# First two expert quads gathered from x with scaled slot matrices, 23 weight places, interleaved last projection chunks

**Profiler page.** The page is one execution under the profiler, slowest core; times in us unless marked ns, Lnnn a source line. Parts: engine busy times, 40 slices in busy tenths (PEclk is TensorE's granted clock), DMA queues, the critical chain, the costliest instruction groups (busy, mean ns, idle before and its releaser), DMA issues.

```text
span 1702.2 us, 24081 instructions
## 1 busy us (share of the span) xinstructions
PE 1551.7 (91%) x9334; PEld 1033.1 (61%) x9334; DVE 745.3 (44%) x1269; ACT 435.9 (26%) x608; POOL 52.3 (3%) x72
## 2 busy tenths in 40 slices
PE   9999999999997787878899999999999978787885
PEld 9888888788543243423487888888874434233332
DVE  5565656543442222323373757556434423232234
ACT  6344443443100000000254434344420000000002
POOL 0010100100000000000012100000000000000000
PEclk9999999999999887888999999999999978888898
DMA  7745555587999999999964465566799999999998
GB/s 261 221 150 174 171 172 179 216 296 308 420 426 430 430 431 431 431 432 428 407 212 151 155 221 172 172 234 217 267 384 422 429 430 431 431 431 432 431 426 318
DMA packets 149794, 543.87 MB, mean 320 GB/s; under 512 B 15600, under 2 KB 60832, under 8 KB 121952
## 3 DMA queue, kind: packets, MB, share of 16 engines
q1 hardware_dynamic: 140384, 542.16, 80.8%
q10 hardware_dynamic: 9040, 0.49, 0.3%
q0 software_dynamic: 304, 0.31, 0.1%
HBM read 540.83 MB, written 2.10 MB: 319 GB/s over the span
## 4 chain that ended last, share of the span: by engine, by line
PE 69%; DMA 24%; DVE 2%; SPq 2%; ACT 2%; issue 1%; DVEq 0%; ACTq 0%; POOLq 0%
PE psum_G L886 32%; DMA all_places<-in_moe_w 24%; PE psum_S L886 22%; PE psum_A L886 9%; PE psum_T L886 5%; SPq L663 2%; DVE w_lo L494 1%; ACT w_hi L490 1%; ACT arena L1516 0%; DVE h L2469 0%; PE psum_A L893 0%; DVE x L2172 0%; PE psum_T L1146 0%; PE psum_T L893 0%; SPq L613 0%
## 5 line engine op out<-in xcount | busy, mean ns | idle before, releaser
L494 DVE TENSOR_TENSOR w_lo<-ring,w_hi 128x2048 fp32r<-128x2048 f32 x125 | 286.8, 2298 | 263.5 <-ACT w_hi L490 262.3
L886 PE MATMUL psum_A<-all_places,arena 128*32 128x512 f32 x1984 | 268.8, 671 | 64.5 <-DMA all_places<-in_moe_w 61.6
L490 ACT CAST w_hi<-ring 128x2048 fp32r<-128x2048 f32 x126 | 240.2, 1908 | 228.8 <-PE psum_G L886 143.6
L886 PE MATMUL psum_G<-all_places,arena 128*32 128x512 f32 (+1 forms) x1056 | 135.8, 658 | 60.7 <-DMA all_places<-in_moe_w 58.4
L2352 DVE TENSOR_TENSOR x<-x,psum_S 128x512 f32<-128x512 f32 (+1 forms) x132 | 88.4, 671 | 225.3 <-PE psum_S L886 225.3
L886 PEld LDWEIGHTS psum_A<-all_places,arena 128*32 128x32 f32 x1984 | 59.6, 117 | 204.0 <-issue 175.2
L886 PE MATMUL psum_G<-w_hi,xT_pair 128*128 128x512 f32 x512 | 161.2, 391 | 0.0
L2179 DVE COPY arena<-psum_A 128x512 f32<-128x512 f32 x54 | 37.3, 691 | 240.5 <-PE psum_A L886 234.9
L886 PE MATMUL psum_G<-xT_pair,w_hi 128*128 128x512 f32 (+1 forms) x448 | 139.7, 370 | 1.5 <-DVE w_lo L501 1.0
L886 PE MATMUL psum_S<-xT_pair,w_hi 128*128 128x512 f32 (+1 forms) x448 | 139.2, 369 | 0.0
L886 PE MATMUL psum_S<-arena 128*128 128x512 f32 (+1 forms) x264 | 125.6, 604 | 3.3 <-ACT arena L1771 2.8
(11 more groups left out here) (259 smaller groups left out, 1930.6 us busy)
## 6 DMA issues: line engine op xcount, KB each, us to landing
all_places<-in_moe_w SPq DMA_DIRECT2D x120, 2048.0 KB, 23.7
all_places<-in_moe_w SPq DMA_DIRECT2D x144, 1024.0 KB, 13.2
ring<-in_ml_w_in SPq DMA_DIRECT2D x48, 1024.0 KB, 5.2
ring<-in_sb_w_in SPq DMA_DIRECT2D x47, 1024.0 KB, 5.1
ring<-in_sb_w_out SPq DMA_DIRECT2D x16, 1024.0 KB, 5.0
ring<-in_ml_w_out SPq DMA_DIRECT2D x16, 1024.0 KB, 5.1
x<-in_x SPq DMA_DIRECT2D x4, 512.0 KB, 7.9
out_x<-h SPq DMA_DIRECT2D x3, 512.0 KB, 2.6
```

Source lines behind the costliest of these rows:

```text
L490: act.copy(w_hi[:, slot_place(j), :], ring[:, slot_place(j), :]).then_inc(hi_made, 1)
L494: dve.tensor_tensor(w_lo[:, slot_place(j), :], ring[:, slot_place(j), :], w_hi[:, slot_place(j), :].bitcast(F32), ALU.subtract).then_inc(l ...
L886: return pe.matmul(dst, lhsT, rhs, start=start, stop=stop, skip_group_check=True)
```

**Old kernel.**

| | us |
|---|---|
| median of three runs | 1706.37 (1704.92 to 1708.35) |
| the profiled execution's own time | 1703.9 |
| its span in the profile | 1702.2 |
| PE busy | 1551.7 (91%) |
| DVE busy | 745.3 (44%) |
| ACT busy | 435.9 (26%) |
| expert weight loads (DMA) in the chain that ended last | 24% of the span |
| HBM read | 540.83 MB |

**Task.**

```python
x = x + mixer(rmsnorm(x, norm_mix[i]))          # ends in the projection o @ w_out
h = rmsnorm(x, norm_ffn[i])                     # x * rsqrt(mean(x*x) + eps) * norm_ffn
g_logits, e_logits = h @ w_group + b_group, h @ w_expert + b_expert
# top-1 group of 4, top-2 of its 8 experts, softmax weights -> gates (256, 32)
hid = silu(einsum('td,edf->tef', h, w1)) * einsum('td,edf->tef', h, w3)   # d=2048, f=256
x = x + einsum('tef,efd->td', hid * gates[..., None], w2)
```

**Modification.** The slot matrices of quads 0 and 1 are multiplied by the rows' rstd, and these two quads gather from x itself, at a stride of 16 elements (`xv`); the unscaled slots are made again (`slots_made`) before they are multiplied by the gates. The normalised rows are still written, for the quads from 2 on: parts 2 and 3 before quad 0's gated slots, parts 0 and 1 inside quad 0. Memory of the first half of `h_rows` becomes a 23rd place, used once in each layer, for load 2 of quad 0. The last two column chunks of the output projection are interleaved, so that the inner quarters 2 and 3 have all been read after block 11, and loads 0 and 15 are issued then. Places and issue points of some loads are moved with it.

```diff
-AT_ATTENDED = {10: 21, 11: 1, 12: 2, 13: 3, 14: 5}
+AT_ATTENDED = {10: 21, 11: 1, 12: 9, 13: 22, 14: 5}
-PLACES = 22
-FIRST_PLACES = [21, 20, 11, 12, 15, 16, 4, 7, 0, 1, 5, 8, 3, 6, 9, 10, 2, 13, 17, 18, 14, 19, 11, 12]
+PLACES = 23
+FIRST_PLACES = [21, 20, 22, 1, 15, 16, 4, 7, 0, 12, 5, 8, 3, 6, 9, 10, 2, 13, 17, 18, 14, 19, 11, 12]
-             (2, 0), (2, 1), (2, 2), (2, 3), (3, 2), (3, 3), (3, 0), (3, 1)]
-FIRST_BLOCK, LAST_BLOCK = (0, 0, 0, 2), (3, 3, 3, 1)
+             (2, 2), (2, 3), (3, 2), (3, 3), (2, 0), (2, 1), (3, 0), (3, 1)]
+FIRST_BLOCK, LAST_BLOCK = (0, 0, 2, 2), (3, 3, 1, 1)
+LATE_BLOCKS_READ = 11
...
-        all_places = at("all_places", rows_at + 8 * KB, [P, PLACES, SLOT])
+        all_places = at("all_places", rows_at, [P, PLACES, SLOT])
...
+        def xv(b, k):
+
+            return x[:, b, :].rearrange("p (c k) -> p k c", k=KT)[:, k, :]
+
...
-                for m, j in enumerate((8, 9, 16)):
+                for m, j in enumerate((8, 3, 16)):
                     sp_eng.wait_ge(lo_made, mix_slot(layer, NGROUP, last + m) + 1)
                     load(0, j)
+                    if m == 0:
+                        sp_eng.wait_ge(*split_was_read(layer, NGROUP, LATE_BLOCKS_READ))
+                        load(0, 0, 15)
                 for m, j in enumerate((12, 6, 10)):
                     sp_eng.wait_ge(*split_was_read(layer, NGROUP, last + m))
                     load(0, j, j + 1)
-                    if m == 0:
-                        load(0, 0, 15)
                 sp_eng.wait_ge(*out_filled(layer, 3, 1))
-                load(0, 14)
+                load(0, 14, 2)
...
                 sp_eng.wait_ge(half_read, 3 * layer + 3)
-                load(1, 4, 5)
+                load(1, 4)
+                load(0, 23)
                 sp_eng.wait_ge(*up_done(layer, 0, 0))
-                load(0, 22, 23)
+                load(1, 5)
...
-            def gather(c, n):
+            def gather(c, n, rows):
...
-                        last = mm(psum[bank][:, k * P:(k + 1) * P], hv(b, 4 * c + k), rhs, b == 0, b == 1)
+                        last = mm(psum[bank][:, k * P:(k + 1) * P], rows(b, 4 * c + k), rhs, b == 0, b == 1)
...
                 if more:
+                    rows = xv if isinstance(i, int) and i == 0 else hv
+                    if isinstance(i, int) and i == 1:
+                        pe.wait_ge(h_ready, 4 * layer + 4)
+                        pe.wait_ge(h_late_ready, 4 * layer + 4)
                     pe.wait_ge(disp_ready, i + (layer * NQUAD + 2))
...
                 for c in (2 * half, 2 * half + 1):
-                    if half == 0:
-                        pe.wait_ge(h_ready, 6 * layer + (c + 1) * TB)
-                    else:
-                        pe.wait_ge(h_ready, 6 * layer + c + 3)
-                        pe.wait_ge(h_late_ready, 2 * layer + c - 1)
-                    gather(c, base[f"G{c % 2}"] + half)
+                    gather(c, base[f"G{c % 2}"] + half, xv)
...
+                def h_rows_of(c):
+
+                    act.activation(h_part(0, c), x_part(0, c), ACT.Copy, scale=rstd[:, 0:1]).then_inc(h_ready, 1)
+
+                act.wait_ge(half_read, 3 * layer + 2)
+                h_rows_of(2)
+                h_rows_of(3)
...
                     for q in range(QUAD):
                         silu(q)
+                        if isinstance(i, int) and i == 0 and q < 2:
+                            act.wait_ge(filled["A0"], base["A0"] + 1)
+                            h_rows_of(q)
...
             def slots_of(i):
+
+                slots_made(i)
+                if isinstance(i, int) and i < 2:
+                    for b in range(TB):
+                        dve.tensor_scalar(disp[:, b], disp[:, b], rstd[:, b:b + 1], None, ALU.mult)
                 dve.drain().then_inc(disp_ready, 1)
...
                 def quad(i, more):
 
+                    if isinstance(i, int) and i < 2:
+                        slots_made(i)
...
                     take(0)
+                    if isinstance(i, int) and i == 0:
+                        late_rows(0)
+                        late_rows(1)
...
+                def late_rows(c):
+
+                    dve.tensor_scalar(h_part(1, c), x_part(1, c), rstd[:, 1:2], None, ALU.mult).then_inc(h_late_ready, 1)
+
                 for c in range(4):
-                    if c == 2:
-                        dve.wait_ge(half_read, 3 * layer + 2)
-                        for late in (2, 3):
-                            dve.tensor_scalar(h_part(1, late), x_part(1, late), rstd[:, 1:2], None, ALU.mult
-                                              ).then_inc(h_late_ready, 1)
                     take_rows(c, first_use["gather", layer][f"G{c % 2}"] + c // 2)
...
                 dve.wait_ge(half_read, 3 * layer + 2)
+                late_rows(2)
+                late_rows(3)
                 quad(0, True)
```

More of the change, by code:

```diff
@@ L100 @@
 FIRST_STEPS = [(1 + n, "squares", n) for n in range(8)] + [(13, "rstd", 0), (27, "row", 0)]
-ROUTER_STEPS = [(66, "turn", 0), (74, "turn", 1), (82, "logits", 0), (90, "logits", 1), (104, "turn", 2),
-                (114, "logits", 2), (126, "turn one", 0), (129, "logits one", 0), (130, "turn one", 1), (131, "logits one", 1)]
+ROUTER_STEPS = [(66, "turn", 0), (74, "turn", 1), (82, "logits", 0), (90, "logits", 1), (117, "turn", 2),
+                (123, "logits", 2), (126, "turn one", 0), (129, "logits one", 0), (130, "turn one", 1), (131, "logits one", 1)]
 ML_STEPS = [(0, "score", 0), (4, "sigmoid", 0), (8, "score", 1), (12, "num", 0), (20, "gate", 0),
@@ L128 @@
 FIRST_X_ENDS = (40, 64, 96)
-OUT_ENDS = (56, 64, 96, 128)
+OUT_ENDS = (56, 64, 112, 128)
 SCHEDULES = {}
@@ L550, in place_index @@
         def place_index(n):
-            return n + PLACES - RING if n < RING else (n - RING + 1) % (PLACES - RING)
+            return n + PLACES - RING if n < RING else (2, 3, 4, 5, 1, 0)[n - RING]
         def place_view(n):
@@ L1326, in quad @@
                 if more:
+                    rows = xv if isinstance(i, int) and i == 0 else hv
+                    if isinstance(i, int) and i == 1:
+                        pe.wait_ge(h_ready, 4 * layer + 4)
+                        pe.wait_ge(h_late_ready, 4 * layer + 4)
                     pe.wait_ge(disp_ready, i + (layer * NQUAD + 2))
                     for c in range(2):
-                        gather(c, i * 5 + base[f"G{c}"] + 1)
+                        gather(c, i * 5 + base[f"G{c}"] + 1, rows)
                 turned(QUAD - 1)
@@ L1332, in quad @@
                     for c in range(2, 4):
-                        gather(c, i * 5 + base[f"G{c % 2}"] + 2)
+                        gather(c, i * 5 + base[f"G{c % 2}"] + 2, rows)
                 if not more:
@@ L1732, in experts @@
                 act.wait_ge(rstd_ready, 2 * layer + 2)
-                for c in range(4):
-                    if c == 2:
[L1735 to L1743, removed]
+                act.wait_ge(group_shift, layer + 1)
+                act.activation(gexp, gexp, ACT.Exp).then_inc(group_exp, 1)
+                act.wait_ge(top2_gap, layer + 1)
+                act.activation(dm, dm, ACT.Exp).then_inc(top2_exp, 1)
+                def h_rows_of(c):
[3 more added lines that the diff above has]
+                h_rows_of(3)
                 def quad(i, more):
@@ L1808, in quad @@
                         seed_end()
-                with act.Fori(0, NQUAD - 1) as i:
+                quad(0, True)
+                with act.Fori(1, NQUAD - 1) as i:
                     quad(i, True)
@@ L2180, in by_parity, with slots_made @@
                                        bank[:, :].rearrange("s (w p k) -> s w k p", w=2, k=2))
-            def slots_of(i):
+            def slots_made(i):
                 full = [P, QUAD, CAP]
@@ L2187, in slots_of @@
                                       wide(posm[:, b, bass.ds(i * QUAD, QUAD)].unsqueeze(2), full), ALU.is_equal)
+                dve.drain()
+            def slots_of(i):
+                slots_made(i)
+                if isinstance(i, int) and i < 2:
+                    for b in range(TB):
+                        dve.tensor_scalar(disp[:, b], disp[:, b], rstd[:, b:b + 1], None, ALU.mult)
                 dve.drain().then_inc(disp_ready, 1)
@@ L2398, in experts @@
                 dve.wait_ge(half_read, 3 * layer + 2)
+                late_rows(2)
+                late_rows(3)
                 quad(0, True)
-                with dve.Fori(1, NQUAD - 1) as i:
+                quad(1, True)
+                with dve.Fori(2, NQUAD - 1) as i:
                     quad(i, True)
```

**Effect.**

| | before | after |
|---|---|---|
| median, us | 1705.64 (4 runs, 1704.75 to 1708.35) | 1727.83 (4 runs, 1727.39 to 1728.3) |
| span of the profiled execution, us | 1702.2 | 1725.6 |
| PE busy, us | 1551.7 | 1565.4 |
| HBM read, MB | 540.83 | 540.83 |

What follows compares the result with a forecast made beforehand. The prediction took the weight stream as the bound: PE 6 us later per layer (4 stride, 2 VectorE), some 2 us slack, a loss of about 4.3 us per layer; 1706.4 + 8.6 = 1715 us, range 1702 to 1732.

Steps and rivals of the forecast that it cites:

- what bounds: Around the change the weight stream bounds; PE work counts only where it frees places late enough to starve that stream.
- the direction: Whole kernel: slower, by 8.6 us in all; chance 0.51 of slower by over 0.2%.
- the stride term: First two gathers, reading x at a stride of 16 elements: 150 ns a matmul, 4 us per layer over 128 matmuls.
- the slack: Near 460 us in a layer: some 2 us of queued loads absorb part of PE freeing its places 6 us later.
- the dearer case: Strided gathers on PE: ScalarE's ratio of 1.8 holds in full, some 210 ns a matmul, time near 1730 us; no own chance.
- VectorE's extra work: Before the first gather and the gated slots: scaling pair, two row writes, slots made again; about 2 us more per layer.
- the extra place and the early loads: Idle stretch near 385 us: two loads moved in, one more place worth at most 2.4 us per layer, unused by 460 us.
- faster case: Strided rows read at full speed, VectorE's delay hidden, extra load's 2.4 us per layer survives: 1701.6 us; faster by over 0.2%: 0.26.

**Why the prediction was too low: the price of a strided operand.**

**The main cause.** The kernel is 22 us slower because the gathers of the first two quads of experts (the matmuls by which PE picks the rows of x that go to these experts) load x at a stride of 64 bytes as PE's loaded operand. A gather matmul went from 119 to 227 ns. There are 128 of them per layer, so this is 13.8 us of PE time per layer, and it falls where the weight stream has hardly any loads in hand: memory for the next loads is freed later and the DMA engines wait. Shown from both sides: with the stride taken out of the changed kernel (neighbouring columns of the same x, same waits, so the experts get the columns in another order) it took 1705.5 us, ratio to the kernel before 1.0002; with the stride alone put into the kernel before it took 1725.3 us against 1705.4 us.

**Right: what bounds, and the direction.** The prediction took the weight stream as the bound and said that PE work counts where it frees places too late. The stream's share fell from 1.01 to 0.87 in 430 to 460 us and to 0.66 in 460 to 480 us, and it was 5.1 MB behind at 500 us, which at 430 GB/s is the 12 us by which the first layer ended later.

**Wrong: the size of the stride term.** The step that failed took 150 ns for a strided gather matmul, between the 118 ns of contiguous rows and the 210 ns that ScalarE's ratio of 1.8 gave (two activations on strided x in 2.27 us, one on contiguous x in 0.63 us). No row stood behind 150 ns; it was a value set between the bounds. Measured were 227 ns, a ratio of 1.9. The term was 4 us per layer and measured 13.8 us. The one row that bore on it was close to the truth, though it is a row of another engine. With 227 ns in its place the prediction's own sum gives 14 us per layer, or 1734 us; the first layer lost 12.0 us. So the mechanism was right and this term was mis-sized by 9.8 us per layer, and the slack below took part of that back.

**Luck in the dearer case.** The case in which ScalarE's ratio held in full had been priced near 1730 us, 2 us from the result. That closeness is in part luck: its gathers were 2 us per layer too cheap, its slack 1.5 us too small and VectorE's share 0.4 us too large, and the three cancel.

**A misread row.** The prediction read a line of 64 matmuls in 7.22 us as gathers alone, 113 ns each. It holds 32 gather matmuls and 32 matmuls by w2, so it says nothing of a gather by itself. The 118 ns that went into the sum are sound: 32 gather matmuls took 3.77 to 3.80 us.

The Trainium skill bears on the stride in two pages. Its page "SBUF — State Buffer", section "Door 1: The DMA port swizzle", tells of 16-byte lines that want at least two accesses each for full rate. The runs agree with that: with a stride of 8 bytes, two elements to a line, a matmul took 126 ns, with 16 bytes, one to a line, 242 ns. By that rule alone 16 and 64 bytes would cost the same, and 64 bytes took 227 ns. The same note puts the free stride at "4 fp32", which these runs contradict if it is taken as a stride of 4: 4 float32 elements is the stride that cost 242 ns. The page "TensorE: Matmul & The Clock Gate", section "LDWEIGHTS (loading the stationary operand)", makes a load's time depend on its number of columns alone. Here the measurement decides: with the same 128 columns the profile shows 192 ns contiguous and 311 ns at 64 bytes.

**Nearly right: VectorE's extra work.** VectorE makes the slots that are multiplied by the gates, and PE waits for them after its second group of gathers. The prediction put VectorE's extra work at about 2 us, for two row writes and the slots made again before that wait, and for the scaling before the first gather. PE's wait grew from 2.2 to 3.9 us, 1.7 us; the first gather began only 0.1 us later (421.44 against 421.32 us), since the router's steps ended earlier. Together with the 13.7 us of the four groups of gathers this is 15.5 us. The chain shows PE 15.5 us later at the end of quad 1 (508.37 against 492.85 us).

**Too small: the slack.** The prediction let queued loads absorb 2 us of PE's lateness. PE was 15.5 us late and the layer's end 12.0 us, so 3.5 us were absorbed. The extra early loads do not explain the difference: with the stride alone in the kernel before, without those loads, PE was 13.8 us late and the layer's end 9.7 us, so 4.2 us were absorbed there.

**Wrong in part: nothing for the extra place and the early loads.** The prediction left them out of its sum. That the number of places limits how far ahead the stream gets was right: in 380 to 400 us 5.2 MB came in against 2.6 MB before, and by 500 us the lead without the stride was 45.0 against 44.6 MB, under 1 us in the layer. Without the stride the rest of the change came to a ratio of 1.0002. But when the two row writes were moved behind the gated slots as well, the kernel took 1701.3 us, ratio 0.9977 (interval 0.9968 to 0.9986), with 45.6 MB in at 500 us. So the rest of the change carries a gain of some 4 us, which the row writes ahead of the gated slots had hidden. The prediction's faster case had priced it at 1701.6 us; it needed both faults gone. How much of the gain is the place, how much the early loads and how much the row writes that left the path was not separated. Both runs give the experts the columns in another order, so no kernel with the right output has shown this time.

**What to carry to other kernels.**

Before a copy that only rearranges data is dropped, price the reader that then meets the stride. Here de-interleaving on ScalarE and VectorE had cost nothing on the path (the first gather began at 421.32 us with the copies and at 421.21 us without them and without the stride), and reading at a stride cost PE 108 ns a matmul. Where one engine's rows already show what a stride costs, that ratio is a better first value for another engine than a softened one; here 1.8 stood for 1.9. An earlier issue of transfers helps only up to the next point where they wait for memory to be freed, so whatever delays that point (here two row writes of 0.65 us each) has to be moved with it.

**What the runs showed of the hardware.**

- A matmul with a 128x128 float32 operand load and 128 streamed columns takes nearly twice the time when the load has a stride of 16 or of 64 bytes: 120 ns contiguous, 126 ns at 8 bytes, 242 ns at 16 bytes, 227 ns at 64 bytes. That 16 bytes cost more than 64 was not expected, and no run tells why.
- The other engines pay for the same stride of 64 bytes in x too. ScalarE took 1.17 us for 512 elements against 0.63 us for contiguous x. VectorE's multiplication by a scalar took 0.65 to 0.69 us, and its one contiguous operation of the same kind and shape (a minimum with a constant in the mixer, over two runs of 256 neighbouring elements) took 0.43 us. That is 1.9 and 1.5 times; the two of VectorE also differ in the operation and in where the scalar comes from, so its ratio is a rough one.
